# Sample attention units interleaved with the prompt's output projection and 13 chunks of its up-projection, copied to SBUF for the taps

## The diff under test

The output projection and the first 13 of the 22 up-projection chunks (`STAGED`) are cut into pieces of a few matmuls and put between the 96 sample attention units: units 0 to 31 carry the projection (4 matmuls each), unit 32 the norm's statistics, units 46 to 97 the up chunks (8 matmuls each; units 96 and 97 have no attention left). PSUM is divided anew: values hold one pair of banks instead of two, the projection takes banks 6 and 7, and from unit 46 (and in units 33 to 35) scores have one pair instead of two (`score_pair`), the up parts the other two. For staged chunks ScalarE copies a part from PSUM to an SBUF tile and VectorE makes all three taps from it. ScalarE's program holds exponentials, norm steps, copies and SiLUs in one order. The norm's output `h` moves from VectorE to ScalarE. The layer-1 modulation matmuls are spread over units 32 to 88, the weight loads are reordered to match, and the reload of the sample's `x` waits for the last turned-back attention tile.

```diff
+UP_FROM = 46
+STAGED = 13
+UNITS = 96
+STAGED_PARTS = 2 * STAGED
+MERGED_END = UP_FROM + 2 * STAGED_PARTS + 2
...
+def score_pair(u):
+    return u % 2 if u < 33 or 36 <= u < UP_FROM else 0
...
+    onq1 = [carve(XB, 512) for _ in range(2)]
+    rcp1 = [carve(XB, 16).bitcast(F32) for _ in range(2)]
...
+    stage = [rstd_sb, nmr_sb]
...
+        def output_quarter(u, k0, k1):
+            d, t = u // 4, u % 4 // 2
+            first = u % 2 == 0
+            if first and k0 == 0:
+                claim([6 + t], ("z" if t else "zh", 0, 0, "mix", 0, d))
+            name = ("wo", 0, 0, d // 2)
+            w, w0 = wslot(*name), 1024 * (d % 2)
+            pe.wait_ge("w", *name)
+            for kc in range(k0, k1) if first else range(4 + k0, 4 + k1):
+                if kc < 4:
+                    pe.wait_ge("fo", 0, kc, 0)
+                    pe.wait_ge("fo", 0, kc, 1)
+                else:
+                    pe.wait_ge("attn", 0, 4 * (kc - 4) + 3)
+                ins = mm(bank(6 + t), w[:, w0 + 128 * kc:w0 + 128 * kc + 128], hh[0][:, kc, 512 * t:512 * t + 512],
+                         start=kc == 0, stop=kc == 7)
+            if not first and k1 == 4:
+                ins.then_inc(*C.inc("pe_done", *(("pr", 0, 0, "mix", 0, d) if t else ("prh", d))))
+        def up_half(u, k0, k1):
+            c, part, t = (u - UP_FROM) // 4, (u - UP_FROM) % 4 // 2, (u - UP_FROM) % 2
+            p = up_pair(0, 0, c, part)
+            if t == 0 and k0 == 0:
+                claim([2 * p, 2 * p + 1], ("mid", 0, 0, c, part))
+            w = wslot("up", 0, 0, c)[:, :].rearrange("p (k n) -> p k n", n=256)
+            pe.wait_ge("w", "up", 0, 0, c)
+            for k in range(k0, k1):
+                pe.wait_ge("h", 0, 0, "mix", 0, k)
+                ins = mm(bank(2 * p + t), w[:, k, part * 128:(part + 1) * 128], hh[0][:, k, 512 * t:512 * t + 512],
+                         start=k == 0, stop=k == 7)
+            if t == 1 and k1 == 8:
+                ins.then_inc(*C.inc("pe_done", "up", 0, 0, c, part))
+        def beside(u, second):
+            if u < 32:
+                output_quarter(u, 2 if second else 0, 4 if second else 2)
+            elif u >= UP_FROM:
+                up_half(u, 4 if second else 0, 8 if second else 4)
+        def attention_merged():
+            for v in SCORES_AT[-1]:
+                scores(1, v, score_pair(v))
+            raw = 0
+            for u in range(UNITS):
+                for v in SCORES_AT[u]:
+                    scores(1, v, score_pair(v))
+                if u % 12 == 0:
+                    beside(u, False)
+                    if u > 0:
+                        turn_back(1, u // 12 - 1)
+                    claim([4, 5], ("attn", 1, u // 12))
+                    raw = 0
+                    beside(u, True)
+                    values_sample(u)
+                else:
+                    values_sample(u)
+                    beside(u, False)
+                    beside(u, True)
+                if u in ADA1_AT:
+                    ada_mms(1, ADA1_AT[u], bank(4)[:, 300 + 6 * raw:306 + 6 * raw], False)
+                    raw += 1
+                if u == 32:
+                    stats(0, 0, "mix", 0)
+            turn_back(1, 7)
+            for u in range(UNITS, UP_FROM + 2 * STAGED_PARTS):
+                beside(u, False)
+                beside(u, True)
...
-        attention(0)
-        project(0, 0, "mix", 8, 1)
-        attention(1)
-        ffn_up(0, 0)
+        attention_prompt()
+        attention_merged()
+        ffn_up(0, 0, STAGED)
...
-            if K == NORMS[0] or (l, h, which) == (1, 0, "ffn"):
+            if (l, h, which) == (1, 0, "ffn"):
                 return
...
-        def attention_sample(norm):
-            for u in range(96):
-                exponential(1, u)
-                if u in (0, 2):
+        def attention_merged():
+            norm = post_norm(0, 0, "mix", 0)
+            for u in range(MERGED_END):
+                if u < UNITS:
+                    exponential(1, u)
+                if u % 4 == 1 and 5 <= u <= 29:
+                    cast(0, 0, "mix", 0, u // 4 - 1)
+                if u == 31:
+                    cast(0, 0, "mix", 0, 7)
+                if u in (33, 34):
                     step(norm)
+                if 35 <= u <= 43:
+                    step(norm)
+                    step(norm)
+                at = u - UP_FROM - 2
+                if at >= 0 and at % 2 == 0 and at // 2 < STAGED_PARTS:
+                    stage_part(at // 4, at // 2 % 2)
+                if at >= 5 and (at - 5) % 4 == 0 and (at - 5) // 4 < STAGED - 1:
+                    staged_silu((at - 5) // 4)
+            drain(norm)
+        def stage_part(c, part):
+            act.wait_ge("up", 0, 0, c, part)
+            if c > 0:
+                act.wait_ge("tap", 0, 0, c - 1, part)
+            else:
+                act.wait_ge("n", 0, 0, "mix", 0, 7)
+            activate(stage[part], pair(up_pair(0, 0, c, part)), AF.Copy).then_inc(
+                *C.inc("act_done", "mid", 0, 0, c, part))
+        def staged_silu(c):
+            y = conv[2 * (c % 3) + 1]
+            act.wait_ge("tap", 0, 0, c, 1)
+            activate(y, y, AF.Silu).then_inc(*C.inc("act_done", "silu", 0, 0, c))
...
-                if K == NORMS[0]:
-                    dve.wait_ge("n", *K, d)
-                    dve.wait_ge("dv", 0)
-                    ts(hh[h][:, d, :], xs, dvs(l, h, LGA, d), dvs(l, h, LBA, d), ALU.mult, ALU.add).then_inc(
-                        *C.inc("dve_done", "h", *K, d))
-                    dve.wait_ge("h", *K, d)
-                    out(d)
...
+            if K == NORMS[0]:
+                for d in range(8):
+                    dve.wait_ge("h", *K, d)
+                    out(d)
+                    yield
...
-        def attention_sample(norm):
-            for jb in range(8):
-                if jb > 0:
-                    put_back(1, jb - 1)
-                for _ in range(3):
+        def output_half(d, t):
+            dve.wait_ge("dv", 0)
+            dve.wait_ge(*(("pr", 0, 0, "mix", 0, d) if t else ("prh", d)))
+            xs = xs_[0][:, d, 512 * t:512 * t + 512]
+            stt(xs, bank(6 + t), dvs(0, 0, G1, d), xs).then_inc(
+                *C.inc("dve_done", "z" if t else "zh", 0, 0, "mix", 0, d))
+        def output_sum(d):
+            if d == 1:
+                dve.wait_ge("rt", 1, 7)
+            dve.wait_ge("z", 0, 0, "mix", 0, d)
+            if d > 1:
+                dve.wait_ge("zacc", 0, 0, "mix", 0, d - 1)
+            tt(zacc, xs_[0][:, 0, :] if d == 1 else zacc, xs_[0][:, d, :], ALU.add).then_inc(
+                *C.inc("dve_done", "zacc", 0, 0, "mix", 0, d))
+        def staged_taps(c, part):
+            o0 = VOFF["convf"][0] + 22 * part + c
+            w0, w1, w2 = [vec[:, o0 + 44 * k:o0 + 44 * k + 1] for k in range(3)]
+            y, p = conv[2 * (c % 3) + part], stage[part]
+            if c > 2:
+                dve.wait_ge("act", 0, 0, c - 3)
+            elif part == 0 and c == 0:
+                dve.wait_ge("st", 0, 0, "mix", 0)
+                dve.wait_ge("ot", 0, 15)
+            dve.wait_ge("mid", 0, 0, c, part)
+            ts(y, p, w1, None, ALU.mult, ALU.bypass).then_inc(*C.inc("dve_done", "ymid", c, part))
+            dve.wait_ge("ymid", c, part)
+            y0, p0 = taps_of(y, p, 0, True)
+            stt(y0, p0, w0, y0).then_inc(*C.inc("dve_done", "tap0", 0, 0, c, part))
+            dve.wait_ge("tap0", 0, 0, c, part)
+            y2, p2 = taps_of(y, p, 0, False)
+            stt(y2, p2, w2, y2).then_inc(*C.inc("dve_done", "tap", 0, 0, c, part))
+        def attention_merged():
+            norm = post_norm(0, 0, "mix", 0)
+            for u in range(MERGED_END):
+                if u % 12 == 0 and 0 < u <= UNITS:
+                    put_back(1, u // 12 - 1)
+                if u % 4 == 2 and u < 32:
+                    output_half(u // 4, 0)
+                if u % 4 == 0 and 4 <= u <= 32:
+                    output_half(u // 4 - 1, 1)
+                    if 1 <= u // 4 - 1 <= 6:
+                        output_sum(u // 4 - 1)
+                if u in (33, 34):
                     step(norm)
-                normalise(1, jb)
+                if 37 <= u <= 44:
+                    step(norm)
+                    step(norm)
+                at = u - UP_FROM - 2
+                if at >= 0 and at % 2 == 0 and at // 2 < STAGED_PARTS:
+                    staged_taps(at // 4, at // 2 % 2)
+                if at >= 1 and at % 2 == 1:
+                    step(norm)
+                if u % 12 == 11 and u < UNITS:
+                    normalise(1, u // 12)
             drain(norm)
-            put_back(1, 7)
...
-        sp.wait_ge("o", 1, 95)
+        sp.wait_ge("ot", 1, 7)
```

More of the change, by code:

```diff
@@ L106, in blocks_of, with place_loads @@
     return [(0, 512), (512, 512)] if (l, h, which) == LAST else [(0, 1024)]
+def place_loads(known):
+    slot, before, busy = {}, {}, {}
```

(190 more changed lines are left out.)

40 lines of the change are left out of this document (21 added, 19 removed).

## The program it belongs to

```python
for l in range(DEPTH):
    hp = modulate(xp, sh1_p, sc1_p)
    hs = modulate(xs, sh1_s, sc1_s)
    if l % 2 == 0:       # [Fourier mixer || attention] @ w_out
        op, kp, vp = even_mixer(hp, ..., None)
        os_, _, _ = even_mixer(hs, ..., (cache_k, cache_v))
    ...
    xp = layer_norm(ALPHA * xp + g1_p * op)
    fp = conv_ffn(modulate(xp, sh2_p, sc2_p), w_up, conv_f, w_down)
    ...

def conv_ffn(h, w_up, conv_w, w_down):
    u = conv3_centred(h @ w_up, conv_w)      # three taps along the tokens
    a, g = jnp.split(u, 2, axis=-1)
    return (jax.nn.silu(g) * a) @ w_down
```

## Where the time went without the edit

| | us |
|---|---|
| median time of the kernel | 1572.3 |
| fastest time | 1570.9 |
| profiled execution: span from first to last instruction (slowest core) | 1569.7 |
| spans of the eight cores in it | 1565.4 to 1569.7 |
| TensorE busy | 1435.2 (91%) |
| VectorE busy | 1026.0 (65%) |
| ScalarE busy | 677.1 (43%) |
| GpSimd busy | 483.1 (31%) |
| mean granted TensorE clock, share of full | 0.978 |

### Profiler output for the unedited kernel

The page is one execution under the profiler, slowest core; times in us unless marked ns, Lnnn a source line. Parts: engine busy times, 40 slices in busy tenths (PEclk is TensorE's granted clock), DMA queues, the critical chain, the costliest instruction groups (busy, mean ns, idle before and its releaser), DMA issues.

```text
span 1569.7 us, 21873 instructions; the slowest of 8 cores (1565.4 to 1569.7 us)
## 1 busy us (share of the span) xinstructions
PE 1435.2 (91%) x8176; PEld 675.1 (43%) x8176; DVE 1026.0 (65%) x1050; ACT 677.1 (43%) x750; POOL 483.1 (31%) x379
## 2 busy tenths in 40 slices
PE   0578887889999999999999999999999999999994
PEld 0235543554444444444444444444444444444442
DVE  0126874545777777899722776876999524999546
ACT  0234456995444433555412333334555414444324
POOL 1013713001444623344422004004344322444431
PEclk9989998999999999999999999999999999999997
DMA  9974525757444543444544425424444533555692
GB/s 184 224 164 91 102 54 101 122 102 175 75 74 81 89 79 61 68 81 71 103 76 81 74 41 101 73 46 73 72 81 71 104 67 54 108 117 116 109 170 106
DMA packets 39766, 150.77 MB, mean 96 GB/s; under 512 B 5360, under 2 KB 7920, under 8 KB 39408
## 3 DMA queue, kind: packets, MB, share of 16 engines
q0 software_dynamic: 29584, 124.14, 46.3%
q1 hardware_dynamic: 10080, 25.24, 5.1%
HBM read 264.05 MB, written 9.44 MB: 174 GB/s over the span
## 4 chain that ended last, share of the span: by engine, by line
PE 76%; DVE 8%; ACT 7%; issue 3%; DMA 3%; SPq 2%; DVEq 0%; ACTq 0%
PE psall L345 76%; ACT x L695 4%; DMA x<-xT 3%; ACT convr L695 3%; SPq L1453 2%; DVE convr L943 2%; DVE x L943 1%; DVE convr L946 1%; DVE actr L943 1%; DVE convr L1052 1%; ACT rstd L695 1%; DVE rstd L946 0%; DVE convr L952 0%; DVE x L946 0%; DVE rstd L949 0%
## 5 line engine op out<-in xcount | busy, mean ns | idle before, releaser
L345 PE MATMUL psall<-h,slot 128*128 128x512 bf16 x3840 | 833.9, 380 | 4.7 <-DVE convr L943 2.9
L345 PEld LDWEIGHTS psall<-h,slot 128*128 128x128 bf16 x3840 | 375.4, 98 | 460.6 <-issue 11.1
L946 DVE SCALAR_TENSOR_TENSOR convr<-psall,vec,convr 128x1023 f32<-128x1023 f32 (+1 forms) x352 | 447.8, 1280 | 77.4 <-ACT convr L695 58.1
L345 PE MATMUL psall<-actr,slot 128*128 128x512 bf16 x1664 | 360.8, 379 | 3.7 <-DVE actr L943 3.7
L695 ACT ACTIVATE convr<-psall,vec 128x1024 f32<-128x1024 f32 x176 | 196.2, 1115 | 297.7 <-POOL actr L1356 175.4
L345 PEld LDWEIGHTS psall<-actr,slot 128*128 128x128 bf16 x1664 | 162.7, 98 | 200.5 <-issue 4.7
L1356 POOL TENSOR_TENSOR actr<-convr 128x1024 bf16<-128x1024 f32 x88 | 208.5, 2370 | 9.4 <-ACT convr L695 5.8
L946 DVE SCALAR_TENSOR_TENSOR x<-psall,dv,x 128x1024 f32<-128x1024 f32 (+1 forms) x72 | 83.7, 1164 | 186.7 <-PE psall L345 186.7
L695 ACT ACTIVATE convr<-x 128x1024 f32<-128x1024 f32 (+3 forms) x81 | 76.9, 961 | 278.0 <-DVE x L946 264.9
L1347 POOL DMA_DIRECT2D slot<-w_up x88 | 50.9, 578 | 393.8 <-PE psall L345 373.3
L943 DVE TENSOR_TENSOR x<-x,rstd 128x1024 f32<-128x1024 f32 (+1 forms) x144 | 168.2, 1174 | 3.9
(11 more groups left out here) (76 smaller groups left out, 672.8 us busy)
## 6 DMA issues: line engine op xcount, KB each, us to landing
slot<-w_up POOLq DMA_DIRECT2D x88, 512.0 KB, 5.1
slot<-w_down POOLq DMA_DIRECT2D x40, 704.0 KB, 7.0
slot<-w_ada POOLq DMA_DIRECT2D x32, 768.0 KB, 9.2
x<-xT SPq DMA_DIRECT2D x24, 512.0 KB, 28.8
slot<-w_conv POOLq DMA_DIRECT2D x16, 768.0 KB, 7.5
slot<-w_out POOLq DMA_DIRECT2D x16, 512.0 KB, 5.1
yT<-x SPq DMA_DIRECT2D x8, 512.0 KB, 2.6
yT<-x SPq DMA_DIRECT2D x16, 256.0 KB, 2.1
```

What stands on the lines that cost most here:

```text
L345: return pe.e.matmul(*a, **k)
L946: return dve.e.scalar_tensor_tensor(out=out, in0=in0, scalar=scalar, in1=in1, op0=op0, op1=op1)
```

## Expected

TensorE was taken as the limit, except in attention, bound by ScalarE, with waits of the merged stage's own. The terms gave 538 us against 517 us at the up-projection's end; less some overlap, 1587 us, range 1565 to 1608.

## Timing with the edit

New time over old: 1.0171, so slower.

The changed kernel takes 1599.5 us (median) against 1571.8 us before: a ratio of 1.0171, with a 95% interval of 1.0157 to 1.0185. It is 27.7 us slower. Some executions, whatever the kernel, last longer with one die or both at a lower clock; the ratios and the times of the experiments leave these out, the two medians here do not (they would be 1599.1 and 1571.3 us).

The account below looks back on a forecast made before the run.

Parts of the forecast that it names:

- Attention leaves 0.26 us of TensorE idle per unit: Attention before the change: a unit needs 0.7 us of TensorE but a 1.0 us exponential, so TensorE waits 0.26 us.
- at most 32 us are to be had: From 219.8 us to the up-projection's end: about 265 us of matmuls in 297.5 us, so packing wins 32 us at most.
- The filled units 0 to 31: Attention units merged with the output projection: TensorE's, about 0.68 + 0.87 us each, 52 us with transitions.
- Waiting of 8 us for the last sums and of 32 us for the post-norm: Before the first up chunk: TensorE mostly waits 8 us for sums and statistics, then post-norm, about 31 us, summed as 32.
- Four hand-overs of the single value pair for 8 us: Units 46 to 97: four transitions through the single value pair cost 8 us.
- Two table loads for each SiLU, behind a single score pair, 2.3 us each, 25 us in all: Units 46 to 97: load, SiLU and load, 3.6 us, delay the next scores about 2.3 us a chunk, 11 times.
- The sum: End of the up-projection: 220 + 52 + 8 + 32 + 163 + 63 = 538 us, against 517 us before.
- 163 us were summed: Units 46 to 97: TensorE 124 us, modulation 6 us, four value-pair transitions 8 us, table-load delays 25 us.
- about 6 us were taken off for waits that might overlap: After the sum of 538 against 517 us: some overlap of the waits was deducted, giving 1587 us for the kernel.
- The strongest way to the other side: Merged stage: the score wait absorbs the table loads and the transitions hide, so not slower, about 1558 us.

## Review

### Why the prediction was right in direction and short in size

**The main cause.** The change is 27.7 us slower (1599.5 against 1571.8 us), and by the traces it loses a little over 14 us in each of two places. The first is the way to the first staged up-projection chunk: 102.8 us for the projection and 46 attention units, where they took 88.5 us before. The post-norm, which had run beside attention, now stands between the projection and that chunk, and during its 16 passes on VectorE, 19.8 us, TensorE is busy for 9.4 us. With none of the 13 chunks staged, unit 46 still began at 320.3 us instead of 307.5 us, and the kernel took 1593.0 us, 20.8 us more than before (the other 8 us come in the 50 units behind, 63.4 us against 55.5); with the post-norm's steps spread over later units as well, unit 46 began at 307.4 us. The second place is the staged units: 160.8 us for what took 146.2 us. There ScalarE's table loads and the meeting of VectorE with GpSimd cost it: with SiLU replaced by a copy and GpSimd's product cut to 128 of 1,024 columns, these units took 135.7 us and the kernel 1575.7 us. That kernel leaves work out; it shows where the time goes.

Without staged chunks the rest of the loss could be undone step by step: the post-norm's steps spread gave 5.5 us, `h` on VectorE instead of ScalarE 5.4 us, and a second pair of PSUM banks for the values, with the turn-back three units later, 11.9 us (9.7 us by the median core), down to 1570.2 us, level with before. Each size is what the step gave on top of those ahead of it. They are not terms of the change's 27.7 us: in the change the post-norm cannot reach past the first staged chunk, and in its staged units TensorE waits only 2.7 us for the value banks. What the second pair would give there was not run.

**Attention leaves 0.26 us of TensorE idle per unit, which the merge can fill; at most 32 us are to be had.** No run tested the bound. The filled units 0 to 31 ran nearly as forecast: 56 us for projection and 32 units, 52 predicted. But the saving there is small, since before the same work took 27.8 us of projection plus about 1.0 us for each of 32 units, some 60 us.

**Waiting of 8 us for the last sums and of 32 us for the post-norm.** Right in mechanism, a little short: 10.2 and 36.4 us. The wait was put down to 16 passes of 1.22 us on VectorE, and in the trace they run from 296.17 us for 19.79 us without a gap. TensorE's clock was at 0.50 meanwhile, and a unit's ten matmuls took 1.16 us, where they take 0.74 us at the full clock; but TensorE idled for half of that time and VectorE not at all, so the clock did not set its length. What was short is the rest of the term, some 12 us for what stands around the passes: it took 11.1 us from the stretch's start to the first pass and 5.6 us from the last to the first up matmul.

**Four hand-overs of the single value pair for 8 us.** Too much for the change: in units 46 to 97, filled with up matmuls, TensorE waits for the copy only four times, 0.68 us each. Too little where nothing stands beside attention: without staged chunks, with the norm spread and `h` on VectorE, a second pair and the later turn-back brought 11.9 us for five hand-overs. By the medians of the cores that stretch of attention was 9.9 us shorter, and 6.0 us of it were faster matmuls, at a clock of 0.81 instead of 0.65 on the slowest cores, for the same 1,013 matmuls. There the larger part of a short wait's price came through the clock, and a list of waits does not show that.

**Two table loads for each SiLU, behind a single score pair, 2.3 us each, 25 us in all.** The mechanism is right: the trace shows 22 loads of 1.28 us and eleven waits for the exponential, 19.4 us in all, and with SiLU replaced by a copy of the same length every one of these waits vanished. As a price it was wrong: only 9.8 us came back. Without the loads VectorE and GpSimd met more often: the middle tap, 0.75 us alone, took 2.8 us where they did, and its mean rose from 1.06 to 1.62 us. VectorE fell behind, and TensorE waited 9.7 us at the turn-backs, where it had not waited at all. Cutting GpSimd's product short as well gave another 14.0 us, 1575.7 us, with the mean at 0.82 us. That the loads had kept the two engines out of step is the likely reading; the short product with the loads left in was not run. The 25 us came out near the price of the pair (9.8 + 14.0 us) by chance; it is not that of the loads.

The Trainium skill says of this in "SBUF — State Buffer", section "Who interferes with whom", that VectorE's tensor_scalar in a two-port mode and a GpSimd instruction exclude each other for a whole instruction, by order of issue. The trace agrees: a tap that began 0.13 us after a 2.36 us product ended 0.56 us after it, at 2.79 us.

"ScalarE: Activation LUTs" of the Trainium skill, section "What ACT_TABLE_LOAD costs", states about 2.66 us for a switch of table sets, 1.28 us of it the load. The trace of the change agrees on the load only: from the end of one exponential to the start of the next there are 3.68 us with two loads and a SiLU of 1.06 us, so a switch cost about 1.31 us here.

**The sum.** It came to 538 us for the end of the up-projection; 545.2 us were measured, with no stage off by more than 4.5 us. In units 46 to 97 the terms cancelled by luck: 163 us were summed and 160.8 measured, but the loads' waits were 19.4 us instead of 25, the hand-overs' 2.7 instead of 8, and TensorE was busy for 138.7 us instead of 130. Five blocks of eight up matmuls took 3.0 to 3.6 us there instead of 1.89, which is 7.1 us of that; the sum had no term for the clock. Then about 6 us were taken off for waits that might overlap, which gave 1587 us. There was no such overlap, since the stages follow one another on TensorE; that deduction and the 7 us by which the stages were short make up the 12.5 us between 1587 and 1599.5. The strongest way to the other side, in which score waits absorb the loads, did not happen.

### What to carry to other kernels

Work put into an engine's idle gaps also moves what used to hide there. Here the post-norm had run within a 100 us stage, and once its consumer stood in that same stage it lay on the path. Before merging, count the buffers that the guest takes from the host, and look where nothing fills their hand-overs: one pair of PSUM banks for the values instead of two cost 2.7 us of waits where up matmuls stood beside attention, and the second pair, with a later turn-back, gave 11.9 us where nothing did. A wait that the trace attributes to one cause is not the price of that cause; remove it, and look at what waits next.

### What the runs showed of the hardware

A VectorE tensor_scalar on fp32 from SBUF to SBUF took 0.75 us alone and 2.79 us when a GpSimd product of 2.36 us had started just before; over the 26 taps its mean was 0.82 us with the product cut short, 1.06 us in the change and 1.62 us without the table loads.

TensorE's clock fell in stages that were busy, but with recurring gaps: 0.54 granted where a unit's matmuls were followed by 1.30 us of idle time, 0.65 over 88.9 us of attention with 11 hand-over waits of 9.1 us in all, 0.81 over 77.5 us of the same work with two such waits of 3.0 us (the slowest core of each profile). Eight matmuls of 512 columns took 3.22 us instead of 1.89 us behind a wait of 2.33 us before 359.84 us, and 1.89 us behind a wait of the same length before 421.97 us; what decides between the two was not settled.
